# Loading the scale of the first norm ahead of its shift, and adding the shift behind the first projection

## What was changed

The rows of scale are loaded first and those of shift behind them. Chunk 0 is projected from the tokens with the scale alone, in four blocks of four tiles, with the `ada0_pair` calls of the next row between the tiles. During chunk 1 each tile of the tokens gets its shift (`shift_mid` on VectorE, `shift_hi` on ScalarE, `shift_lo` on VectorE) before TensorE projects it. The shift's part of chunk 0 is made as a row product of the shift columns with chunk 0's weights (`first_shift`), spread over the tokens (`first_rows`) and added to the staged chunk (`add_first_rows`), which is then stored. A ninth row, the first of `w_ada1`, goes the same way as the other eight; VectorE's sums for it in chunk 1 are gone. The ring has nine places, all outside `w_raw` and `stage`; the units of chunk 1 are loaded between those of the later rows, and the tables in front of chunk 2.

```diff
-N_ADA0 = 64
-N_PAIRS = N_ADA0 // 2
-COLUMNS_AFTER = {4 * m + (7 if m % 2 == 0 else 5): m for m in range(7)}
-PROJECT_AFTER = {8 * b + 11 + x: 4 * b + x for b in range(3) for x in range(4) if 4 * b + x < 11}
+N_ADA0 = 72
+SHIFTED = 8
+FIRST_ROWS = 8
+A1_ROWS = 9
+PAIRS_AT = {0: (0,), 1: (1, 2), 2: (3,)}
...
-W_UNIT_AFTER = {16 * b + 7 + 4 * x: (2 * b + x,) for b in range(4) for x in range(2)}
-FIRST = [x for u in range(N_ADA0) for x in [("ada", u)] + [("w", j) for j in W_UNIT_AFTER.get(u + 1, ())]]
-RING0 = 15
+W_UNIT_AFTER = {8 * b + 8 + 2 * x: [("w", 2 * b + x)] for b in range(4) for x in range(2)}
+for j in range(UNITS):
+    W_UNIT_AFTER.setdefault((40, 42, 48, 50, 56, 58, 64, 66)[j], []).append(("w1", j))
+FIRST = [x for u in range(N_ADA0) for x in [("ada", u)] + W_UNIT_AFTER.get(u + 1, [])]
+RING0 = 9
...
-                    name, col = "w_ada0", (m // 2 + m % 2 * 4) * NC
+                    name, col = ("w_ada1", 0) if m == SHIFTED else ("w_ada0", (m + 4) % 8 * NC)
+                elif kind == "w1":
+                    if u >= RAW:
+                        sp.wait_ge(w_lo_ready, KT + (2 * u + 2 - 2 * RAW))
+                        sp.sem_inc(raw_taken, 1)
+                    dst, landed = w_raw[:, u % RAW, :, :], w_landed[u % RAW]
+                    name, i, col = "w_in0", u, 3072
                 else:
...
-            load_chunk(C_L0 + 1, "w_in0", 3072, ada=shift_scale(0))
-            load_chunk(C_L0 + 2, "w_in0", 3584, ada=shift_scale(1), tail=shift_scale(0))
+            for landed in ada_landed:
+                sp.sem_inc(landed, 16 * (KT // ADA))
+            load_tables()
+            load_chunk(C_L0 + 2, "w_in0", 3584, ada=shift_scale(1))
...
+                if isinstance(c, int) and c == C_L0 + 1:
+                    pe.wait_ge(shifted, kt + 1)
...
+            def first_shift():
+                pe.wait_ge(ada0_read, 8)
+                for i in range(4):
+                    for j in range(4):
+                        kt = i * 4 + j
+                        last = nc.tensor.matmul(ps[32 * j:32 * j + 32, ADA0_ROW, :], modcol0[:, 2 * kt:2 * kt + 32],
+                                                w_first[:, kt, :], start=(i == 0), stop=(i == 3))
+                last.then_inc(first_shift_done, 1)
+            def first_rows():
+                pe.wait_ge(row_taken, FIRST_ROWS + 1)
+                for c, bank in enumerate((MOD_ROWS[0], ADA0_ROW)):
+                    last = nc.tensor.matmul(ps[:, bank, :], sel_wide[c], rows[0], start=True, stop=True)
+                last.then_inc(first_rows_ready, 1)
             def ada0_finish(m):
                 pe.wait_ge(row_taken, m + 1)
-                if m >= 2:
-                    pe.wait_ge(ada0_read, m // 2)
+                if m == A1_ROWS:
+                    pe.wait_ge(first_added, 1)
+                elif m >= 2:
+                    pe.wait_ge(ada0_read, m - 1)
                 for x in range(4):
                     at = m % 2 * 8 + 2 * x
                     last = nc.tensor.matmul(ps[:, MOD_ROWS[0], at:at + 2], rows[m % 2][:, x * P:(x + 1) * P],
...
-            for i in range(N_PAIRS):
+            pe.sem_inc(mod_ready, 1)
+            for i in range(4):
                 ada0_pair(i)
                 if i == 0:
                     square_sums()
                 if i == 1:
                     spread_roots()
-                if i + 1 in COLUMNS_AFTER:
-                    ada0_finish(COLUMNS_AFTER[i + 1])
-                if i + 1 in PROJECT_AFTER:
-                    project_tile(C_L0, 0, PROJECT_AFTER[i + 1], F=0)
-            ada0_finish(7)
-            for kt in range(11, KT):
-                project_tile(C_L0, 0, kt, F=0)
-            project_chunk(C_L0 + 1, 1)
-            project_chunk(C_L0 + 2, 2, finish_at(2, 0, False))
+            ada0_finish(0)
+            def columns_inside(m):
+                def step(slot):
+                    if slot % (4 * TT) == 3 * TT + 1:
+                        ada0_finish(m)
+                return step
+            for c in range(2):
+                for b in range(4):
+                    m = 4 * c + b + 1
+                    for x in range(4):
+                        project_tile(C_L0 + c, c, 4 * b + x, columns_inside(m) if m < SHIFTED else None,
+                                     F=0 if c == 0 else None)
+                        for i in PAIRS_AT.get(x, ()):
+                            ada0_pair(4 * m + i)
+                        if m == SHIFTED and x == 0:
+                            first_shift()
+                        if m == SHIFTED and x == 1:
+                            first_rows()
+            ada0_finish(A1_ROWS)
+            project_chunk(C_L0 + 2, 2)
+            pe.wait_ge(ada0_read, A1_ROWS)
...
-                act.wait_ge(ada0_taken, UNITS * (m + 1))
+                if m == FIRST_ROWS:
+                    act.wait_ge(first_shift_done, 1)
+                else:
+                    act.wait_ge(ada0_taken, UNITS * (min(m, SHIFTED) + 1))
                 if m >= 2:
-                    act.wait_ge(ada0_done, m - 1)
+                    act.wait_ge(ada0_done, min(m - 1, 8))
                 nc.scalar.copy(ada_sum[:, m % 2, :], ps[:, ADA0_ROW + m % 2, :]).then_inc(row_taken, 1)
+            def shift_hi(kt):
+                act.wait_ge(shift_mid_done, kt + 1)
+                nc.scalar.copy(hT_hi[:, kt, :], shifted_rows[kt % 2]).then_inc(shift_hi_done, 1)
             act.sem_inc(sq_done, 4 * TT - KT)
             for kt in range(KT):
@@ -1115,20 +1174,33 @@
             act.wait_ge(setup_dve, 2)
             nc.scalar.activation(small[:, 10:12], small[:, 8:10], ACT.Exp).then_inc(setup_act, 1)
             for b in range(4):
-                ada0_row(2 * b)
-                for kt in range(4 * b, 4 * b + 3):
+                for kt in range(4 * b, 4 * b + 2):
                     split_hi(C_L0, kt)
-                ada0_row(2 * b + 1)
+                ada0_row(b)
                 for kt in range(4 * b, 4 * b + 4):
                     feed_hi(0, kt)
-                    if kt == 4 * b + 1:
-                        split_hi(C_L0, 4 * b + 3)
-            for kt in range(AHEAD):
-                split_hi(C_L0 + 1, kt)
-            evacuate(C_L0, 0)
-            with act.Fori(0, 2) as i:
-                split_chunk(i + (C_L0 + 1))
-                evacuate(i + (C_L0 + 1), i + 1)
+                    if kt < 4 * b + 2:
+                        split_hi(C_L0, kt + 2)
+            split_hi(C_L0 + 1, 0)
+            ada0_row(4)
+            shift_hi(0)
+            split_hi(C_L0 + 1, 1)
+            shift_hi(1)
+            evacuate(C_L0, 0, filled=first_copied)
+            for kt in range(KT):
+                k = kt + AHEAD
+                split_hi(C_L0 + 1 + k // KT, k % KT)
+                if kt % 4 == 2 and kt < 14:
+                    ada0_row(5 + kt // 4)
+                if kt == 12:
+                    ada0_row(FIRST_ROWS)
+                if kt == 14:
+                    ada0_row(A1_ROWS)
+                if k < KT:
+                    shift_hi(k)
+            evacuate(C_L0 + 1, 1)
...
+            def ada0_scale(b):
...
-                                            modcol[F // 2][:, 16 + k, cond:cond + 1],
-                                            modcol[F // 2][:, k, cond:cond + 1], ALU.mult, ALU.add)
+                    if F == 0:
+                        x = x0_rows[:, k, c0:c1]
+                        nc.vector.tensor_scalar(x, x, modcol[0][:, 16 + k, cond:cond + 1], None, ALU.mult)
...
+            def shift_mid(kt):
+                dve.drain()
+                for cond, (c0, c1) in enumerate(((0, TS * P), (TS * P, NTOK))):
+                    nc.vector.scalar_tensor_tensor(shifted_rows[kt % 2][:, c0:c1], hT_hi[:, kt, c0:c1].bitcast(F32),
+                                                   modcol[0][:, kt, cond:cond + 1], hT_lo[:, kt, c0:c1].bitcast(F32),
+                                                   ALU.add, ALU.add)
+                dve.drain().then_inc(shift_mid_done, 1)
+            def shift_lo(kt):
+                dve.wait_ge(shift_hi_done, kt + 1)
+                nc.vector.tensor_tensor(hT_lo[:, kt, :], shifted_rows[kt % 2], hT_hi[:, kt, :].bitcast(F32),
+                                        ALU.subtract).then_inc(shifted, 1)
+            def add_first_rows():
+                dve.wait_ge(first_copied, 1)
+                dve.wait_ge(first_rows_ready, 1)
+                for t in range(TT):
+                    last = nc.vector.tensor_tensor(stage[:, t, :], stage[:, t, :], ps[:, MOD_ROWS[0] if t < TS else ADA0_ROW, :],
+                                                   ALU.add)
+                last.then_inc(first_added, 1)
+                dve.drain().then_inc(stage_full, 1)
             for b in range(4):
                 x0_norm(b)
                 if b == 0:
                     lambda_sums()
-                for kt in range(4 * b, 4 * b + 3):
+                for kt in range(4 * b, 4 * b + 2):
```

(95 more changed lines are left out.)

## The computation

```python
def ada_modulate(x, cond, w_ada, b_ada, norm_g):
    mod = jax.nn.silu(cond) @ w_ada + b_ada
    ...
    shift, scale, gate = jnp.split(mod[:, None, :], 3, axis=-1)
    h = rms_norm(x, norm_g) * (1 + scale) + shift
    return h, gate
...
    z = h @ w_in
```

## Where the time went without the edit

| | us |
|---|---|
| median of 3 runs (2434.82 to 2439.47) | 2434.91 |
| profiled execution | 2437.9 |
| its span | 2436.3 |
| TensorE busy in the span | 2360.6 (97%) |
| VectorE busy | 1603.8 (66%) |
| ScalarE busy | 895.8 (37%) |

### Its profile

The page is one execution under the profiler, slowest core; times in us unless marked ns, Lnnn a source line. Parts: engine busy times, 40 slices in busy tenths (PEclk is TensorE's granted clock), DMA queues, the critical chain, the costliest instruction groups (busy, mean ns, idle before and its releaser), DMA issues.

```text
span 2436.3 us, 35445 instructions
## 1 busy us (share of the span) xinstructions
PE 2360.6 (97%) x11572; PEld 1923.2 (79%) x11572; DVE 1603.8 (66%) x2925; ACT 895.8 (37%) x2019; POOL 388.3 (16%) x463
## 2 busy tenths in 40 slices
PE   5999999999999999999999999999999999999996
PEld 2578888888878888878888888888888888888885
DVE  5456777688776667776456666666666665665876
ACT  3222333333233232223245544555545444432223
POOL 0001011121012110000122332222222222101000
PEclk8999999999999999999999999999999999999998
DMA  9955444544445656645532333344243333347666
GB/s 363 371 173 170 158 155 159 168 150 150 154 158 191 235 188 220 217 140 176 162 116 94 123 126 121 119 134 131 93 138 125 119 110 121 114 155 248 202 199 238
DMA packets 172188, 407.25 MB, mean 167 GB/s; under 512 B 18992, under 2 KB 19632, under 8 KB 166032
## 3 DMA queue, kind: packets, MB, share of 16 engines
q1 hardware_dynamic: 135408, 259.04, 32.4%
q0 software_dynamic: 36368, 145.92, 17.3%
q10 hardware_dynamic: 272, 0.52, 0.1%
HBM read 344.99 MB, written 71.17 MB: 171 GB/s over the span
## 4 chain that ended last, share of the span: by engine, by line
PE 79%; DVE 9%; ACT 4%; DVEq 3%; issue 2%; DMA 2%; SPq 2%; POOL 0%; ACTq 0%; POOLq 0%
PE ps L679 64%; PE ps L571 4%; PE ps L562 4%; PE ps L547 2%; DVE w_lo L1493 2%; DVE ada_sum L1525 1%; DVE small L1372 1%; DMA w_raw<-in_w_ada_dram 1%; PE ps L661 1%; SPq L421 1%; DVEq L1518 1%; PE ps L695 1%; PE ps L749 1%; ACT w_hi L1021 1%; PE ps L771 1%
## 5 line engine op out<-in xcount | busy, mean ns | idle before, releaser
L679 PE MATMUL ps<-w_hi,hT_hi 128*128 128x512 f32 x2248 | 908.5, 404 | 5.2 <-DVE hT_lo L1606 3.3
L679 PE MATMUL ps<-w_hi,hT_lo 128*128 128x512 f32 x2248 | 879.8, 391 | 0.0
L679 PE MATMUL ps<-w_lo,hT_hi 128*128 128x512 f32 x2248 | 878.0, 391 | 0.0
L1493 DVE TENSOR_TENSOR w_lo<-w_raw,w_hi 128x512 fp32r<-128x512 f32 x544 | 397.8, 733 | 295.5 <-ACT w_hi L1021 288.3
L679 PEld LDWEIGHTS ps<-w_hi,hT_hi 128*128 128x128 f32 x2248 | 423.1, 188 | 96.3 <-issue 9.0
L1021 ACT CAST w_hi<-w_raw 128x512 fp32r<-128x512 f32 x544 | 335.5, 619 | 436.0 <-PE ps L679 430.4
L679 PEld LDWEIGHTS ps<-w_hi,hT_lo 128*128 128x128 f32 x2248 | 422.1, 188 | 92.6
L679 PEld LDWEIGHTS ps<-w_lo,hT_hi 128*128 128x128 f32 x2248 | 423.7, 188 | 73.5 <-issue 1.4
L1525 DVE SCALAR_TENSOR_TENSOR ada_sum<-w_raw,cond,ada_sum 128x512 f32<-128x512 f32 x480 | 357.4, 786 | 33.4 <-DMA w_raw<-in_w_ada_dram 8.0
L679 PE MATMUL ps<-hT_hi,w_hi 128*128 128x512 f32 x512 | 208.2, 407 | 0.0
L679 PE MATMUL ps<-hT_lo,w_hi 128*128 128x512 f32 x512 | 200.6, 392 | 0.0
(11 more groups left out here) (227 smaller groups left out, 2598.9 us busy)
## 6 DMA issues: line engine op xcount, KB each, us to landing
w_raw<-in_w_in_dram SPq DMA_DIRECT2D x208, 512.0 KB, 3.9
w_raw<-in_w_ada_dram SPq DMA_DIRECT2D x256, 256.0 KB, 2.9
z<-stage POOLq DMA_DIRECT2D x27, 1280.0 KB, 5.1
w_raw<-in_w_out_dram SPq DMA_DIRECT2D x64, 512.0 KB, 4.4
work<-in_w_ada_dram SPq DMA_DIRECT2D x24, 512.0 KB, 11.6
w_raw<-in_w_ada_dram SPq DMA_DIRECT2D x24, 512.0 KB, 11.4
work<-o POOLq DMA_DIRECT2D x8, 1280.0 KB, 8.7
work<-z POOLq DMA_DIRECT2D x28, 320.0 KB, 4.2
```

The source lines that it names most:

```text
L679: last = nc.tensor.matmul(ps[:, t, :], held, moving, start=(kt == 0 and i == 0), stop=(kt == KT - 1 and i == 2))
L1493: nc.vector.tensor_tensor(w_lo[:, kt % RING, :], w_from(c, kt), w_hi[:, kt % RING, :].bitcast(F32), ALU.subtract).then_inc(w_lo_ready, 1)
```

## Forecast, written ahead of the run

TensorE, almost always busy from its first projected tile, was taken to set the end. Terms -12.6, +18, +4, +14.5 and -3 sum to +21: 2456 us, between 2444 and 2467.

## On the chip

Change in run time: +1.5%.

The kernel with the change takes 2472.8 us (median of 4 runs, 2471.01 to 2473.49) against 2436.7 us before (2434.82 to 2439.47): ratio 1.0146, 95% interval 1.0133 to 1.0159. It is slower by 36 us; 2456 us, 2444 to 2467, had been forecast. The profiled execution has a span of 2471.9 us.

A forecast was written before the change was run, and what follows sets the result against it.

The forecast's parts named there:

- The earlier start: First projected tile: with scale alone one row is enough, so it starts near 44 us instead of 56.66, 12.6 us earlier.
- The added work of TensorE: From the first tile to the end of chunk 1: more pairs, column products and a row product, +18 us.
- 11 pairs: On TensorE, 32 pairs instead of 21 lie behind the first tile, each 1.00 us: +11 us.
- three column products: On TensorE, three more column products behind the first tile at 0.98 us each: +3 us.
- the row product of the shift: On TensorE, the shift's row product is four pairs' worth of work: +4 us.
- The spreading of the shift row: On TensorE, spreading the row product cancels against the sums dropped in chunk 2; no net time.
- The waits inside the two chunks: Chunks 0 and 1: every block still waits for its columns, with eight blocks instead of four: +4 us.
- The new wait: Between chunks 1 and 2: late load, splits, shift adding, store, copy; about 18 us, 3.5 covered by the last tile: +14.5.
- That deduction: In the wait before chunk 2: median loading times include waiting in a busy queue, so 3 us are taken off.
- The rival by which it would have been faster: Store and load stay hidden, added pairs fill former waits, the earlier start shows: 2430 us; chance of faster 0.07.

## Review

### Why the direction was right and the size too small

The kernel became 36 us slower for two reasons, against which the earlier first tile wins 13.3 us. First, TensorE, which limits this part, needs 30.2 us more from its first projected tile to the end of chunk 1: 24.8 of work and 5.4 of waits. Of the work 11.0 us are pairs that had run before the first tile or belong to the ninth row. Second, there is a new wait of 17.7 us between chunk 1 and chunk 2. Loading the tables behind the second unit of chunk 2 again, which takes the late load out of that wait, made the kernel 12.4 us faster (2460.4 us).

- **The earlier start.** The forecast put the first projected tile near 44 us instead of 56.7, since one row of scale is enough. It started at 43.3. Right.
- **The added work of TensorE.** The forecast was 11 pairs (+11), three column products (+3) and the row product of the shift (+4), +18 us in all. The pairs cost 11.0 us more, and the row product 3.6, near the forecast. What failed is the rest, for TensorE was busy 24.8 us more. The column products cost 0.3 us and not 3: only one more of them runs in this stretch (two more behind the first tile, not three), and in the middle of a projected tile one took 0.80 us, where between pairs it had taken 0.98, both at full clock. Three terms had been put at nothing. The spreading of the shift row takes 2.0 us here; the forecast let it cancel against work dropped in chunk 2. Two tiles ran at half clock in whole or in part: the first (5.14 us, 4.20 before) and the first of chunk 1 (6.45 us, where a tile between pairs takes 3.63), 3.8 us together. And 20 tiles that had run in a row at 3.42 us each now stand between pairs, where one takes 3.63 to 3.67. By these times that is about 4.4 us, an estimate; 4.1 of the 24.8 us are left for it. That added matmuls are paid in full was tested in part: with 12 of the 16 matmuls of the row product left out, its stretch was 2.6 us shorter, and 2.5 of that came through to the start of chunk 2. No run leaves out the added pairs; their price is read from the trace.
- **The waits inside the two chunks.** The forecast was +4 us, because eight blocks instead of four wait for their columns; measured +5.4 (9.4 us idle, 4.0 before). The sum is near, but that is luck: those waits grew by 1.7 us only. The other 3.7 us are one place that the forecast had not seen. At the step from chunk 0 to chunk 1 ScalarE copied chunk 0 out only after the shift of the second tile, so that TensorE waited 3.7 us and then ran its tile at a granted clock of 0.50, which is 1.2 of 2.4 GHz. With the copy put first (and the tables loaded later) it waited 0.8 us, ran at 1.00, and the kernel gained 4.25 us over the one with only the tables moved. The Trainium skill, TensorE: Matmul & The Clock Gate, section "HAM oscillation — how this bites in real kernels", says that a wait for a load can send the array back to half rate, so that the next tile starts cold; this trace agrees, with the 0.50 from 129.2 to 135.0 us, though the wait here was for a copy.
- **The new wait.** The forecast named its links: the tables and chunk 2 are loaded only when the 72 units are taken, the late unit holds VectorE's split, that holds the adding of the shift rows, and the store of stage and the copy of chunk 1 follow. All of it is in the chain of waits. The size was too small: 14.5 us, of which 3 were taken off because median loading times include a busy queue. That deduction failed: from the issue of the tables to the landing of the unit it took 7.4 us (212.73 to 220.15), and 7.3 had been forecast before the deduction. The store took 7.65 us, not 5.5, and 0.7 us between the adding and the store had not been counted; so the wait was 17.7 us and not 11.5. Loads of 0.70 MB moved while this store ran, and almost none beside the 4.76 us store of chunk 1 before the change; but in the kernel that adds ahead of the split a store took 6.45 us beside 1.33 MB, so why this one took 7.65 stays open. With the tables moved, chunk 2 started at 219.5 us instead of 233.8, and 3.2 us of the wait were left; with the load left late and the adding put ahead of the split, at 224.5, and 9.3 were left. So the load alone costs 9.3 us and the store alone 3.2; it is the series that costs 17.7.
- **Chunk 2.** The forecast let the spreading of the shift row cancel against the column sums dropped from chunk 2. TensorE is spared those sums (1.84 us), but the time is not: the first head's work on VectorE begins when chunk 1 has been stored and the loads behind that store have landed, 17.3 us behind the start of chunk 2 (251.06 - 233.78) instead of 14.5 (213.71 - 199.2), and 32 us of VectorE's chain behind it set the end of that stretch in both kernels. That costs 2.4 us more. Of the resulting 37.0 us the span shows 35.6; where the other 1.4 came back was not traced.

In sum the forecast was -12.6 + 18 + 4 + 14.5 - 3 = +21; measured -13.3 + 24.8 + 5.4 + 17.7 + 2.4 = +37.0. The direction was right, and so were the causes named for the earlier start, for the pairs and for the new wait. The two mis-sized terms are the work of TensorE (18 for 24.8) and the wait behind chunk 1 (11.5 for 17.7); the waits inside the chunks had the right size for the wrong reason. The rival by which it would have been faster, that store and load stay hidden, is out: even with the load early and the copy moved, so that only 3.2 us are left between the chunks, the kernel takes 2456.2 us, 19.6 more than before. By its trace chunk 1 ends at 212.0 us instead of 199.2 (12.8 later), 3.2 are between the chunks, and chunk 2 takes 3.9 more up to the end of VectorE's chain; that makes 19.9.

### What to carry to other kernels

Starting the limiting engine earlier wins only what it would have waited; if that time held other work of the same engine (here 7 of the 32 pairs; 4 more came with the ninth row), subtract this work first, and add what the reordering itself needs. When a finished buffer gets one more operation before it can be stored, follow the whole series to the engine that needs the buffer again, and look at what stands ahead of that operation in its engine's order: a load that had been harmless can hold it. The Trainium skill, Perfetto Trace Analysis, section "Optimization Strategy", advises to find the gaps of the most contended engine and what they wait for; here the two lines of TensorE's waits behind chunk 1 held half of the result.

### What the runs showed of the hardware

- The half clock can come after the wait is over. In the kernel that only loads the tables behind the second unit of chunk 2, TensorE did 0.95 us of column products and then waited 2.3 us before chunk 2; it ran the first matmuls at full clock and lost it while busy (stretch and length, busy us of TensorE, its weight loads, VectorE, ScalarE, GpSimd, clock, DMA share, GB/s):

```profile
219.40:220.30 0.90, 0.84 (x3) 0.70 (x4) 0.00 (x0) 0.90 (x3) 0.00 (x0) 0.90 0.92 371
220.30:223.40 3.10, 3.10 (x9) 2.38 (x8) 0.77 (x2) 2.12 (x4) 0.56 (x1) 0.50 1.03 375
```

- How long the half clock lasts in the first projected tile differs between profiles. In the changed kernel and the four made from it, which are alike up to there, this tile took 5.14, 6.56, 5.47, 5.91 and 5.38 us. A difference of a microsecond between two of these profiles need not come from an edit.
- A pair costs the same with half of its matmuls. Two pairs with two of their four matmuls, which write 32 partitions each, took 1.84 us (8 records) and the full ones 1.85 (16); in the timeline of full pairs two records of different matmuls start within 0.02 us of each other.
- The 1280 KB store of chunk 1 took 4.76 us before the change, when almost nothing else moved, and 5.25 to 8.78 us in the kernels after it. It was longest, 8.78 us from 217.68 us on, in the kernel with the copy put first, where SyncE's loads moved 2.18 MB in the same time. The Trainium skill, DMA: Bandwidth & Descriptors, section "Issuing engines are not separate DMA queues", says that transfers issued by different engines share the same 16 DMA engines and interleave; these runs agree with that, but the bytes beside a store do not set its time alone: the store of chunk 1 took 6.45 us beside 1.33 MB in the kernel that adds ahead of the split, and that of chunk 0 took 7.65 beside 0.70 MB in the changed kernel.
